# Fourth head's key and query transposes and score product one place later in each attention round of a two-block transformer kernel (one NeuronCore)

**Profile.** The page is one execution under the profiler, slowest core; times in us unless marked ns, Lnnn a source line. Parts: engine busy times, 40 slices in busy tenths (PEclk is TensorE's granted clock), DMA queues, the critical chain, the costliest instruction groups (busy, mean ns, idle before and its releaser), DMA issues.

```text
span 2565.9 us, 42564 instructions
## 1 busy us (share of the span) xinstructions
PE 2535.3 (99%) x14200; PEld 2218.7 (86%) x14200; DVE 1758.5 (69%) x2876; ACT 1273.1 (50%) x2312; POOL 255.5 (10%) x298
## 2 busy tenths in 40 slices
PE   7999999999999999999999999999999999999999
PEld 6888888888888888889999988888888888888888
DVE  7787789866886788676555556667675565664664
ACT  6666555444444444556555565455453443443442
POOL 0000114310330233100000000000100000000000
DMA  6454445655555555546555545556555555555554
GB/s 234 160 170 157 157 140 189 195 183 192 184 180 192 188 188 187 191 130 200 176 174 167 181 130 190 188 190 208 176 194 191 190 184 196 189 187 196 181 196 132
DMA packets 179293, 463.69 MB, mean 181 GB/s; under 512 B 18107, under 2 KB 37471, under 8 KB 179167
## 3 DMA queue, kind: packets, MB, share of 16 engines
q1 hardware_dynamic: 178494, 459.91, 54.8%
q0 software_dynamic: 672, 2.11, 0.3%
HBM read 459.81 MB, written 2.14 MB: 180 GB/s over the span
## 4 chain that ended last, share of the span: by engine, by line
PE 89%; DVE 5%; ACT 2%; issue 1%; DMA 1%; POOL 0%; SPq 0%; POOLq 0%; DVEq 0%; ACTq 0%
PE G L744 65%; PE SB L744 22%; DVE wlo L1528 2%; PE MB L744 1%; DVE wlo L1516 1%; PE SB L1073 1%; ACT y L1316 0%; ACT whi L1229 0%; DMA x<-in_xT 0%; PE SB L1154 0%; ACT y L1323 0%; ACT whi L1215 0%; DMA raw<-in_in 0%; DVE y L1945 0%; DMA raw<-in_up 0%
## 5 line engine op out<-in xcount | busy, mean ns | idle before, releaser
L744 PE MATMUL G<-hS,whi 128*128 128x512 f32 (+1 forms) x2752 | 966.3, 398 | 14.9 <-DVE wlo L1528 12.8
L1528 DVE TENSOR_TENSOR wlo<-raw,whi 128x1024 fp32r<-128x1024 f32 (+3 forms) x670 | 761.3, 1176 | 132.3 <-ACT whi L1229 118.8
L744 PE MATMUL G<-hS,wlo 128*128 128x256 f32 x2720 | 736.8, 281 | 0.9 <-DVE hS L1999 0.9
L1229 ACT ACTIVATE whi<-raw 128x1024 fp32r<-128x1024 f32 (+3 forms) x670 | 633.5, 989 | 136.7 <-PE SB L744 43.1
L744 PE MATMUL G<-aS,whi 128*128 128x512 f32 (+1 forms) x1952 | 677.1, 397 | 0.9 <-DVE og L1659 0.7
L744 PEld LDWEIGHTS G<-hS,whi 128*128 128x128 f32 x2752 | 508.2, 188 | 129.9 <-DVE wlo L1528 11.9
L744 PEld LDWEIGHTS G<-hS,wlo 128*128 128x128 f32 x2720 | 514.4, 189 | 15.6 <-DVE hS L1999 1.3
L744 PE MATMUL G<-aS,wlo 128*128 128x256 f32 x1928 | 518.9, 281 | 0.0
L744 PE MATMUL SB<-whi,hS 128*128 128x512 f32 (+1 forms) x1600 | 469.1, 370 | 0.0
L1294 ACT ACTIVATE tmp<-G 128x256 f32<-128x256 f32 x310 | 118.4, 382 | 696.7 <-PE G L744 696.5
L744 PEld LDWEIGHTS G<-aS,whi 128*128 128x128 f32 x1952 | 356.8, 188 | 77.8 <-DVE og L1659 1.0
(11 more groups left out here) (194 smaller groups left out, 2018.7 us busy)
## 6 DMA issues: line engine op xcount, KB each, us to landing
raw<-in_up SPq DMA_DIRECT2D x304, 512.0 KB, 4.5
raw<-in_dn SPq DMA_DIRECT2D x160, 512.0 KB, 4.5
raw<-in_in SPq DMA_DIRECT2D x192, 256.0 KB, 3.3
raw<-in_in SPq DMA_DIRECT2D x64, 512.0 KB, 4.5
raw<-in_out SPq DMA_DIRECT2D x64, 512.0 KB, 4.6
raw<-in_dn SPq DMA_DIRECT2D x64, 448.0 KB, 3.9
raw<-in_mix SPq DMA_DIRECT2D x64, 384.0 KB, 3.1
raw<-in_mix SPq DMA_DIRECT2D x64, 320.0 KB, 3.3
```

Source lines behind the costliest of these rows:

```text
L744: return pe.matmul(o, w, m, start=start, stop=stop, skip_group_check=False)
L1229: act.activation(whi[:, slot, a * P:b * P], raw[:, h0 % RAW_SLOTS, 0:(b - a) * P], ACT.Copy).then_inc(hi_done, 1)
L1528: dve.tensor_tensor(wlo[:, slot, a * P:b * P], raw[:, h0 % RAW_SLOTS, 0:(b - a) * P], whi[:, slot, a * P:b * P].bitcast(F32), ALU.subtract ...
```

**Old kernel.**

| | us |
|---|---|
| median of 3 runs | 2567.39 (2566.72 to 2568.24) |
| the profiled execution | 2567.68 |
| its span, first to last instruction | 2565.9 |
| outside the span | 1.8 |
| TensorE busy | 2535.3 (99%) |
| VectorE busy | 1758.5 (69%) |
| ScalarE busy | 1273.1 (50%) |

**Reference program.**

```
h = rms_norm(x, g_mix)
proj = h @ w_in                                  # 12 + 8 heads of width 128, q, k and v, and two gates
qa = head_rms(a_qkv[:, :, 0], q_norm_a)          # RMS norm of each head's q and k
ka = head_rms(a_qkv[:, :, 1], k_norm_a)
...
logits = einsum(qs, kk) * SCALE + bias           # masked, per head
p = exp(logits - max); out = (p / sum(p)) @ v
```

**Modification.** One line of the table: OA keeps point 36 and is now alone there; B3 moves from 36 to 37 and S3 from 37 to 38. D3 stays at 39, T3 at 41, O3 at 43.

```diff
 IN2_STEPS = [...
-             ("B3", 36), ("OA", 36), ("S3", 37), ("D3", 39), ("Q4", 40), ("R4", 41), ("T3", 41), ("O3", 43),
+             ("OA", 36), ("B3", 37), ("S3", 38), ("D3", 39), ("Q4", 40), ("R4", 41), ("T3", 41), ("O3", 43),
```

**Forecast.** The prediction took PE, busy 99% of the span, as the bound. Its only nonzero term, longer waits at O3 over four rounds, gave 3.9 us: 2567.39 + 3.9 = 2571.3 us, range 2566.7 to 2573.6.

**Effect.** The kernel needs nearly the same time, 0.15% more.

| | before | after |
|---|---|---|
| median, us | 2566.68 (2564.76 to 2569.88, 22 runs) | 2571.12 (2568.15 to 2573.25, 22 runs) |
| ratio | | 1.0015, 95% interval 1.0008 to 1.0022 |
| profiled execution, its span | 2567.68, 2565.9 | 2568.15, 2566.4 |

By the medians the change costs 4.4 us, by the ratio 3.9; the interval of the ratio allows 2.1 to 5.6 us. The forecast was 2571.3 and 3.9 us. That the span is only 0.5 us longer is no contradiction, but a trap: the profiled execution of the changed kernel is the fastest of its 22, and it gained its lead before the stage in question.

The account below looks back on a forecast made before the run.

Parts of the forecast that it names:

- OA takes B3's place: Point 36 in the second block's attention: the 0.66 us wait for TA's copies goes over to OA; term 0.
- B3 a point later: B3 at point 37: same PE time, term 0, returns to projection at most 0.1 us a round.
- S3 a point later: S3 at point 38 starts 2.08 us later; PE waits 0.95 to 1.1 us more a round at O3.
- the chain: ACT's queue from S3's exponentials through split, D3 and Q4 to T3's copy: 2.08 us late becomes 1.0.
- The last link: From T3's copy on DVE to O3 on PE: less than 0.05 us of slack, stall 1.0 us.
- The fourth round: Steps lying in mix2: splits shorter but tied the same way, O3 already waits, so 1.0 us again.
- The whole point arrives at O3: Rival: S3's 2.08 us reach O3 unshortened, 8.3 us in four rounds, 2575.7 us; chance 0.13.
- Nothing happens: Rival: unseen slack between Q4 and T3's copy swallows the delay, 2567.4 us; chance 0.10.
- faster: Rival: OA starts without B3's wait, 0.66 us a round vanish, 2564.8 us at best; chance 0.04.
- The clock falls at O3: Rival: PE's clock drops after the O3 stalls, 10.4 us in four rounds, 2577.8 us; chance 0.03.

Follow-up runs that it names:

- The swap alone: Against the kernel before: OA put ahead of B3, both at point 36, S3 at 37; ratio 1.0001, round 94.40 us.
- S3 only: Against the changed kernel: B3 back at 36 ahead of OA, S3 still at 38; ratio 1.0016, round 95.41 us.
- B3 only: Against the changed kernel: S3 back at 37, right behind B3 at 37; ratio 1.0017, round 95.47 us.
- D3 at 38: Against the changed kernel: D3 moved from 39 to 38, ahead of the split of point 38; ratio 1.0002, round 94.58 us.
- S3 at 39: Against the changed kernel: S3 moved from 38 to 39, right ahead of D3; ratio 1.0012, round 95.11 us.
- D3 behind Q4: Against the changed kernel: D3 moved from 39 to 40, behind Q4, and behind Q4 in mix2 too; ratio 1.0011, round 95.38 us.
- O3 at 44: Against the changed kernel: O3 moved from 43 to 44; ratio 1.0001, round 94.37 us.

**Why the prediction was right.**

- *OA takes B3's place: 0.* Right. The swap alone measures -0.03 us a round, and all four OA carry the wait that B3 had.
- *B3 a point later: 0, up to 0.1 a round.* Right while S3 follows: "S3 only", which leaves B3 in its place, takes no less than the changed kernel (95.41 against 95.37). "B3 only" shows the bound of it: without S3's move the cover of B3's copies is 1.0 us short.
- *S3 a point later: the chain.* The links up to the copy came out as stated, measured from T3's transposes: the split starts when ACT is free, 1.60 late (forecast 1.60 to 1.70), D3 follows DVE's half, 1.59 late, Q4 is 0.97 late (forecast 1.0), T3's copy 0.96. The last link was not nil: O3 is only 0.84 late. Before, it started 0.17 behind the recorded end of the copy (1318.72 and 1318.89), after, 0.05 (1317.13 and 1317.18), so 0.12 us was slack, where the prediction gave less than 0.05. Against that, a waiting O3 takes 0.1 longer itself (0.92 recorded instead of 0.81), which the sum put at nothing. The two misses cancel, and that is luck: a round grows by 0.93, just below the forecast's 0.95 to 1.1. "S3 only" shows that this part of the change carries everything, "D3 at 38" and "S3 at 39" that it goes by what ACT has queued ahead of Q4, "D3 behind Q4" that the split behind Q4 passes it on, and "O3 at 44" that O3's missing cover is what makes PE pay.
- *The fourth round: 1.0.* O3 stands 18.95 us behind OA in mix2 (1507.94 and 1488.99) against 17.91 counted from B3's start before (1507.67 and 1489.76), so 1.04. With three rounds of 0.93 that makes 3.8 us; 4.4 were timed, with an interval from 2.1 to 5.6 (0.08 and 0.22% of 2567). That the median itself, 2571.12, came within 0.2 us of the forecast is luck too: the 2567.39 from which the forecast counts is 0.7 above the median of 22 runs, and its 3.9 is 0.5 below the difference of the medians.
- *The whole point arrives at O3* didn't happen: 0.93 of 2.08. *Nothing happens* and *faster* are out by the rounds. *The clock falls at O3*: after the longest wait of these steps, 1.41 us at the O3 in mix2, PE's pairs start 0.35 us apart (1509.49 and 1509.84 below), the pace of the later pairs of the earlier trace rows, not 0.67. The same holds in the kernel before after 2.08 us at 61.40, its longest wait apart from that at its start. The granted clock can't decide here: the profile gives it as 1.00 from 11 to 15 us too, over the slow pairs of the earlier trace rows. The Trainium skill's page TensorE: Matmul & The Clock Gate (section "The HAM clock gate (the "warmup" mystery)") says that the clock falls after idleness. The waits of 1.41 and 2.08 us don't bring that about here; how long one would have to be, no run here shows.

PE's timeline of the kernel after, at the O3 in mix2, and below it that of the kernel before, at the wait of 2.08:

```profile
1507.94 0.92 PE L744 MATMUL MB<-y,vN 128*128 128x256 f32 x4 [1.41 <-DVE y L1945]
...
1509.49 0.39 PE L744 MATMUL G<-hS,whi 128*128 128x512 f32 x1
1509.72 0.28 PE L744 MATMUL G<-hS,wlo 128*128 128x256 f32 x1
1509.84 0.40 PE L744 MATMUL G<-hS,whi 128*128 128x512 f32 x1
```

```profile
61.40 0.93 PE L744 MATMUL SB<-heads 64*128 64x128 f32 x8 [2.08 <-DVE heads L1667]
...
63.34 0.40 PE L744 MATMUL G<-hS,whi 128*128 128x512 f32 x1
...
63.69 0.40 PE L744 MATMUL G<-hS,whi 128*128 128x512 f32 x1
```

One thing was not foreseen: an S3 that is later still costs less (0.7 us a round at point 39 against 0.93 at 38), because it stands behind the split and not ahead of it. The forecast named no such way, although its rows contain it.

**What to carry to other kernels.**

A step that "has time" still takes a place in two queues; before moving it, walk the queue behind it to the next step that PE waits for, and add up the idle time that each engine has on the way, for PE pays only what is left of the move after it (here 1.1 of 2.08 us were absorbed up to Q4). Where a consumer starts within 0.2 us of its producer's end, as B3 and O3 did before (0.14 and 0.17), there is next to no cover, and here it was better to move the consumer than to defend the producer: a point of cover before O3 took 1.0 us a round off the changed kernel, one before OA another 0.67. Effects of a tenth of a per cent are read from the period of a repeated stage, which agrees to 0.06 us or better here, not from the span.

**What the runs showed that was not expected.**

Executions of one program differ by 5 us (2568.15 to 2573.25 for the kernel after). In the profiles almost none of this is in the attention rounds: the first OA starts anywhere from 1202.89 to 1208.09 us, while the rounds of one profile repeat to within 0.06 us in all of them. Two profiles of the same kernel differ by 2.75 us at this point, and the traces show where: the second is 1.06 us behind at the transposes near 61 us (L1073), 3.87 behind at those near 255, and the distance grows evenly between them, by about 0.1 us every 7, without a wait of PE that would account for it. Then the first profile waits 1.83 us for a copy (L1843) where the second waits 0.6, which gives 1.2 back. Why one execution runs the stretch from 61 to 255 us faster than the other, no run here shows.
